# Block 1's projections in three rounded products, with its convolution branches reordered

### Which function is being tuned?

```python
mod = jax.nn.silu(c) @ w_ada[l] + b_ada[l]          # also for c_ctx
shift, scale, gate = jnp.split(mod, 3, axis=-1)
hl = rmsnorm(x, norm_g[l]) * (1.0 + scale[:, None, :]) + shift[:, None, :]
hc = rmsnorm(ctx, norm_g[l]) * (1.0 + scale_c) + shift_c      # 256 context rows
zl = jnp.split(hl @ w_in[l], PROJ_SPLITS, axis=-1)  # 4 x 256, 4 x 512, 3 x 256 columns
zc = jnp.split(hc @ w_in[l], PROJ_SPLITS, axis=-1)  # only keys and values are used
ya = short_conv_branch(zl[0], zl[1], zl[2], zl[3], conv_sc[l])   # z_b * conv3(z_c * z_h) * silu(z_g)
yb = neighbourhood_attention(heads(zl[4]), heads(zl[5]), heads(zl[6]), kc, vc, rpb[l])
yb = yb * jax.nn.silu(zl[7])
yc = conformer_branch(zl[8], zl[9], zl[10], ...)    # silu(layernorm(conv31(z_p * sigmoid(z_q)))) * silu(z_g)
y = jnp.concatenate([ya, yb, yc], axis=-1) @ w_out[l]
x = rmsnorm(x + gate[:, None, :] * y, final_g)
```

### What was edited?

All sections of block 1's input projection go over to the split form with three float32r products: x's modulated rows are split into a rounded part (in the buffer of x) and the rest, the context likewise, and the weights come in through the slots that the later blocks use. The gate row is computed as one row at the start, in `modulate` (the G steps), written to DRAM and spread over the partitions in `out1`. The bias table of the attention lay whole in x's buffer; it is now loaded for each head and query tile into one of three small buffers. In `mix1` the order of the branches becomes p and q, then the taps with two steps of the short convolution's sections (h, c, h, c, b, sg) to one tap, then mean and variance, then cg. The core of the diff:

```diff
+def pe_split_T(p, s, T, name, src, cols, ready, h=None, also=None):
+
...
+                T.all_of(ready[k] if ready and isinstance(ready[0], list) else ready)
...
+                if also:
+                    also(c, w)
...
-        s.gate = p.sb(c1, [128, D])
...
-        s.csb = s.cT[:, 0, :].rearrange("p (k c) -> p k c", k=KT)
+        s.hcp = [p.rounded(x, [128, KT, 256]) for x in (s.cT, s.aT)]
+        p.h = (tiled(p.rounded(p.xt, [128, KT, S])), tiled(p.rounded(p.hT, [128, KT, S])))
...
-                                "C.1 C.2 W.6 M.2 C.3 A.0 A.1 W.7 A.2 R.3 M.3 A.3").split()]
+                                "C.1 C.2 G.0 M.2 C.3 A.0 G.1 A.1 G.2 A.2 W.6 W.7 R.3 G.3 M.3 A.3").split()]
...
+        if step == "G":
+            w = p.weight(p.a["w_ada"][0, :, 2 * D + n * 256:2 * D + n * 256 + 256], KT, 256)
+            u = s.U["gate", n] = p.g.next()
+            T.wait_ge(*u.before)
+            T.wait_ge(*w.there)
+            mm(T, u.x[0:2, 0:256], [(cs2[:, k, :], w.w[:, k, :]) for k in range(KT)]).then_inc(*T.fill(u))
+            w.done = u.full
...
+    p.use_slots()
+    for c0 in range(1024, 1536, 128):
+        p.announce(p.a["w_in"][0][:, c0:c0 + 128], KT, 128)
...
-            V.wait_ge(*s.N.U[NT - 1, 0].free)
-            V.wait_ge(*s.Nc.U[1, 0].free)
-            for w, x in ((0, p.hT), (1, s.hcT)):
-                v.tensor_scalar(x[:, 2 * c, :], x[:, 2 * c, :], s.ab[:, c, w:w + 1], s.modT[:, c, w:w + 1],
-                                ALU.mult, ALU.add).then_inc(*V.step())
-            s.ready[2 * c].append(V.prev)
+            for N in (s.N, s.Nc):
+                for h in range(2):
+                    V.wait_ge(*N.U[N.n - 1, h].free)
+            for q in range(2):
+                k = 2 * c + q
+                for w, x in ((0, p.hT), (1, s.hcT)):
+                    v.tensor_scalar(x[:, k, :], x[:, k, :], s.ab[:, c, 2 * q + w:2 * q + w + 1],
+                                    m_of(s, c, q, w), ALU.mult, ALU.add).then_inc(*V.give(s.s_mod))
+            low_parts(p, s, V, 2 * c)
+
+
+def m_of(s, c, q, w):
+
+    return s.modT[:, c, 2 * q + w:2 * q + w + 1]
+
+
+def low_parts(p, s, L, k):
+
+    L.wait_ge(*s.s_high.at(2 * k + 2))
+    for (hi, lo), x in ((both_parts(p), p.hT), (s.hcp, s.hcT)):
+        L.e.tensor_tensor(lo[:, k, :], x[:, k, :], hi[:, k, :].bitcast(F32), ALU.subtract).then_inc(*L.step())
+    s.ready[k].append(L.prev)
+
+
+def both_parts(p):
+
+    return [x.rearrange("p k t c -> p k (t c)") for x in p.h]
 
 
 def act_modulate(p, s, A):
...
+            for k in (2 * c, 2 * c + 1):
+                A.wait_ge(*s.s_mod.at(2 * k + 2))
+                for (hi, _), x in ((both_parts(p), p.hT), (s.hcp, s.hcT)):
+                    a.activation(hi[:, k, :], x[:, k, :], ACT.Copy).then_inc(*A.give(s.s_high))
+    act_splits(p, A)
...
+        if step == "A":
+            low_parts(p, s, G, 2 * int(n) + 1)
+    pool_splits(p, G)
...
+        run(pe_split_T(p, s, T, f"q{ch}", win[:, 1024 + ch * 256:1280 + ch * 256], 256, s.ready if ch else by_rows))
+
+    def context_keys(ch, c, w):
+        u = s.U["kc", ch, c] = p.g.next()
+        T.wait_ge(*u.before)
+        for k in range(KT):
+            ins = three(T, u.x[:, 0:256], (w.block(p.high, k, 0), w.block(p.low, k, 0)), [x[:, k, :] for x in s.hcp],
+                        k == 0, k == KT - 1)
+        ins.then_inc(*T.fill(u))
+
...
+    for ch in range(2):
+        run(pe_split_N(p, s, T, f"v{ch}", win[:, 2048 + ch * 256:2304 + ch * 256], 256, s.ready,
+                       also=lambda w: context_values(ch, w)))
+    for ch in range(2):
+        run(pe_split_N(p, s, T, f"g{ch}", win[:, 2560 + ch * 256:2816 + ch * 256], 256, s.ready))
 
...
-    SP.all_of(s.ready)
-    SP.e.dma_start(s.gate[:, :], p.a["b_ada"][0, 2 * D:3 * D].partition_broadcast(128)).then_inc(s.t_gate[0], 16)
-    s.tb = p.xt[:, :, :].rearrange("p t (s c) -> p t s c", s=16)
-    SP.e.dma_start(s.tb, p.a["tb"]).then_inc(s.t_tb[0], 16)
-    p.sp_weights()
...
-    s.tb = p.xt[:, :, :].rearrange("p t (s c) -> p t s c", s=16)
+    s.tb = [p.sb(c2, [128, 9, 64]) for _ in range(3)]
+    s.t_tb = [p.expect(f"x{n % 3}") for n in range(64)]
+    s.s_bias = p.sig("bias_added")
...
+def sp_attention1(p, s, SP):
+
+    SP.all_of(s.begin)
+
+    def load(n):
+        if n < 64:
+            j, h = n // 8, n % 8
+            lo, hi = window_of(j)
+            slot = lo - 2 * j + 7
+            if n >= 3:
+                SP.wait_ge(*s.s_bias.at(n - 2))
+            SP.e.dma_start(s.tb[n % 3][:, 0:hi - lo, :], p.a["tb"][:, h, slot:slot + hi - lo, :]).then_inc(s.t_tb[n][0], 16)
+    for n in range(5):
+        load(n)
+    yield
+    for n in range(64):
+        yield
+        if n % 2 and n + 1 < 64:
+            load(n + 4)
+            load(n + 5)
+        if n + 2 < 64:
+            yield
+        if n % 8 == 7:
+            yield
+        yield
+
+
+def sp_branches1(p):
+    def section():
+        for unit in range(4):
+            yield from rest(KT - 1)
+            if unit % 2:
+                p.sp_chunks(p.nloaded + 1)
+            yield
+    yield from chain(section(), section(), both(rest(60), chain(*(section() for name in range(4))), 2.0), rest(2), section())
...
 def pe_branches1(p, s, T):
     win = p.a["w_in"][0]
-    yield from pe_gates1(p, s, T)
-    for name, c0 in (("h", 0), ("c", 512)):
-        yield from pe_section_T(p, s, T, name, win[:, c0:c0 + 256], 256, ())
-    yield
     for name, c0 in (("p", 3072), ("q", 3328)):
-        yield from pe_section_T(p, s, T, name, win[:, c0:c0 + 256], 256, ())
-
-    def gates():
+        yield from pe_split_T(p, s, T, name, win[:, c0:c0 + 256], 256, ())
+
+    def short():
+        for c in range(2):
+            for name, c0 in (("h", 0), ("c", 512)):
+                yield from pe_split_T(p, s, T, f"{name}{c}", win[:, c0 + c * 128:c0 + c * 128 + 128], 128, ())
         for name, c0 in (("b", 256), ("sg", 768)):
-            yield from pe_section_T(p, s, T, name, win[:, c0:c0 + 256], 256, ())
-    yield from both(rest(60), gates(), 1.0)
+            yield from pe_split_T(p, s, T, name, win[:, c0:c0 + 256], 256, ())
+    yield from both(rest(60), short(), 2.0)
     for h in range(2):
         u = s.U["mean", h] = p.g.next()
         T.wait_ge(*u.before)
...
+    def short():
+        for chunk in range(2):
+            def c_times_h(c, h, u):
+                V.wait_ge(*u.full)
+                V.wait_ge(*s.U[f"h{chunk}", 0, h].free)
+                v.tensor_tensor(s.t512[h], s.t512[h], u.x[:, :], ALU.mult).then_inc(*V.free(u))
+            yield from on_section_T(s, f"h{chunk}", 128, nothing)
+            yield from on_section_T(s, f"c{chunk}", 128, c_times_h)
+            x, y = s.t512b, aT[:, chunk, :]
+            V.wait_ge(*s.U[f"c{chunk}", 0, 1].free)
+            v.tensor_scalar(y, x[:, :], w3[:, 1, chunk:chunk + 1], None, ALU.mult).then_inc(*V.step())
+            V.own()
+            v.scalar_tensor_tensor(y[:, 1:S], x[:, 0:S - 1], w3[:, 0, chunk:chunk + 1], y[:, 1:S],
+                                   ALU.mult, ALU.add).then_inc(*V.step())
+            V.own()
+            v.scalar_tensor_tensor(y[:, 0:S - 1], x[:, 1:S], w3[:, 2, chunk:chunk + 1], y[:, 0:S - 1],
+                                   ALU.mult, ALU.add).then_inc(*V.give(s.s_conv))
+
         def b_times(c, h, u):
             V.wait_ge(*u.full)
+            V.wait_ge(*s.s_conv.at(2))
             v.tensor_tensor(half(aT, c, h), half(aT, c, h), u.x[:, :], ALU.mult).then_inc(*V.free(u))
         yield from on_section_T(s, "b", 256, b_times)
         V.wait_ge(*s.U["b", 1, 1].free)
...
-    yield from both(taps(), gates(), 1.0)
+    yield from both(taps(), short(), 2.0)
...
+    SP.wait_ge(*s.t_grow)
+    SP.e.dma_start(s.gate[:, :], p.gr[0].partition_broadcast(128)).then_inc(s.t_gate[0], 16)
```

More of the change, by code:

```diff
@@ L1068, in dve_modulate @@
     V.wait_ge(*p.t_const)
-    V.wait_ge(*s.s_silu.at(2))
-    v.tensor_copy(s.csb[:, :, :], s.cs[:, 0:8].unsqueeze(2).broadcast_to([128, 8, 128])).then_inc(*V.give(s.s_csb))
+    V.wait_ge(*s.t_brow)
     for step, n in START:
@@ L1090, in dve_modulate @@
             v.scalar_tensor_tensor(split(s.ab[:, c, :], 2), split(m[:, 4:8], 2), 1.0, gv, ALU.add, ALU.mult
-                                   ).then_inc(*V.give(s.s_ab))
+                                   ).then_inc(*V.step())
+        if step == "G":
+            u, cols = s.U["gate", n], slice(n * 256, n * 256 + 256)
+            V.wait_ge(*u.full)
+            v.tensor_tensor(s.grow[:, cols], u.x[0:1, 0:256], s.brow[:, cols], ALU.add).then_inc(*V.free(u))
+            s.K["grow", n] = V.prev
         if step == "A":
             V.own()
-            V.wait_ge(*s.N.U[NT - 1, 0].free)
-            V.wait_ge(*s.Nc.U[1, 0].free)
-            for w, x in ((0, p.hT), (1, s.hcT)):
-                v.tensor_scalar(x[:, 2 * c, :], x[:, 2 * c, :], s.ab[:, c, w:w + 1], s.modT[:, c, w:w + 1],
-                                ALU.mult, ALU.add).then_inc(*V.step())
```

(123 more changed lines are left out.)

57 lines of the change are left out of this document (31 added, 26 removed).

### What did one profiled run look like?

The page is one execution under the profiler, slowest core; times in us unless marked ns, Lnnn a source line. Parts: engine busy times, 40 slices in busy tenths (PEclk is TensorE's granted clock), DMA queues, the critical chain, the costliest instruction groups (busy, mean ns, idle before and its releaser), DMA issues. The chain is left out here.

```text
span 3932.7 us, 48567 instructions
## 1 busy us (share of the span) xinstructions
PE 3646.9 (93%) x20480; PEld 2916.5 (74%) x20480; DVE 1666.3 (42%) x3012; ACT 1066.1 (27%) x1986; POOL 680.4 (17%) x582
## 2 busy tenths in 40 slices
PE   8998988878978988999999999999889998899999
PEld 3586555557866656667889999998877886697789
DVE  2003446844267758923343333335544435213331
ACT  2002223233242333234231111124333232231331
POOL 0000000002221102113421111114411122221352
PEclk9999999989988989999999999999999999999999
DMA  6101000021100101214421111102111121111342
GB/s 241 32 32 54 22 11 1 1 99 64 51 22 22 37 31 54 62 46 142 129 76 44 51 47 44 54 33 76 34 46 49 38 57 39 47 44 46 97 153 102
DMA packets 228890, 229.08 MB, mean 58 GB/s; under 512 B 11696, under 2 KB 185920, under 8 KB 228544
## 3 DMA queue, kind: packets, MB, share of 16 engines
q1 hardware_dynamic: 214848, 200.79, 16.9%
q10 hardware_dynamic: 13824, 25.17, 1.7%
HBM read 188.18 MB, written 37.75 MB: 57 GB/s over the span
## 5 line engine op out<-in xcount | busy, mean ns | idle before, releaser
L356 PE MATMUL pg<-t,t 128*128 128x256 f32 (+1 forms) x7896 | 1491.9, 344 | 56.7 <-ACT t L776 18.1
L356 PEld LDWEIGHTS pg<-t,t 128*128 128x128 f32 x7896 | 1196.9, 194 | 266.4 <-issue 83.1
L356 PE MATMUL pg<-t 128*128 128x256 f32 (+4 forms) x5506 | 1194.4, 371 | 38.3 <-ACT t L1588 11.4
L356 PEld LDWEIGHTS pg<-t 128*128 128x128 f32 (+2 forms) x5506 | 843.9, 193 | 247.7 <-issue 138.9
L522 POOL TENSOR_TENSOR t<-t,t 128x1024 fp32r<-128x1024 f32 x136 | 323.4, 2387 | 1163.6 <-ACT t L514 1163.4
L356 PEld LDWEIGHTS po<-t 128*128 128x128 f32 (+2 forms) x2694 | 365.2, 193 | 72.5 <-issue 33.9
L356 PE MATMUL po<-t 128*128 128x64 f32 (+5 forms) x2694 | 393.1, 296 | 12.6 <-DVE t L1374 8.9
L368 PE MATMUL pg<-t 128*128 128x128 f32 x1160 | 187.1, 294 | 150.6 <-DVE t L2393 22.0
L368 PEld LDWEIGHTS pg<-t 128*128 128x128 f32 x1160 | 143.7, 150 | 236.3 <-issue 98.9
L356 PE MATMUL po<-t,t 128*128 128x512 f32 (+2 forms) x1512 | 299.5, 349 | 3.7 <-DVE t L854 2.8
L356 PEld LDWEIGHTS po<-t,t 128*128 128x128 f32 (+1 forms) x1512 | 235.5, 190 | 46.1 <-issue 7.7
(11 more groups left out here) (385 smaller groups left out, 2641.5 us busy)
## 6 DMA issues: line engine op xcount, KB each, us to landing
t<-in_w_in_dram SPq DMA_DIRECT2D x100, 512.0 KB, 4.3
t<-in_w_ff_dram SPq DMA_DIRECT2D x32, 1024.0 KB, 5.4
gates_between<-t ACTq DMA_DIRECT2D x96, 256.0 KB, 2.2
t<-gates_between SPq DMA_DIRECT2D x96, 256.0 KB, 2.9
t<-in_w_in_dram SPq DMA_DIRECT2D x15, 1024.0 KB, 5.4
t<-in_w_ada_dram SPq DMA_DIRECT2D x12, 1024.0 KB, 9.7
t<-in_x_dram SPq DMA_DIRECT2D x16, 512.0 KB, 9.9
x_between<-t SPq DMA_DIRECT2D x16, 512.0 KB, 2.6
```

Source lines behind the costliest of these rows:

```text
L356: ins = T.e.matmul(out, a, b, start=start and i == 0, stop=stop and i == n - 1, skip_group_check=True)
```

### How long did it take before?

| | us |
|---|---|
| median of 3 runs (3924.76 to 3932.01) | 3930.4 |
| profiled execution: time / its span | 3934.01 / 3932.7 |
| TensorE busy in the span | 3646.9 (93%) |
| VectorE / ScalarE / GpSimd busy | 1666.3 (42%) / 1066.1 (27%) / 680.4 (17%) |
| first product of `project1` begins | 58.5 |
| `mix1` begins | about 307 |
| last transpose of the attention of `mix1` | 777 |
| first product of `out1` begins | 847.7 |
| mean granted TensorE clock, share of full | 0.963 |

### Did it help?

The edit saved 0.54% of the run time.

The kernel after took 3906.36 us (median, 3900.27 to 3917.47) against 3930.4 before, each the median of five executions: a ratio of 0.9946, 95% interval 0.9929 to 0.9964. It is faster by 24 us; the prediction was 3850, with a range from 3800 to 3898. The profiled execution has a span of 3902.7 us against 3932.7.

The account below looks back on a forecast made before the run. The prediction took block 1 as bound by TensorE in the projections and by TensorE and VectorE in turn in the mixing stage. Its terms, -43 - 64 + 25 + 2 (output stage) = -80 us, gave 3850 us, range 3800 to 3898.

Parts of the forecast that it names:

- Projections, forecast -43: Block 1's projection stage: rounded triples replace 128 float32 products of 512 columns and 320 of 256, saving 23 + 20 = 43 us.
- Mixing stage, forecast -64: Block 1's mixing stage: cheaper products 40 us, removed gate products 14, new order 30, less 20 given back: net 64 us saved.
- 224 products save 40 us, the gate's 32 leave (14 us): Mixing stage: 224 products made cheaper save 40 us of TensorE time, and removing the gate's 32 products saves 14 us.
- The 20 us that the prediction gave back: Mixing stage: the attention's chain (scores, bias, maximum, exp, transposes) has less filler to hide behind in in-order engines, costing 20 us.
- The order, forecast -30: Mixing stage: one tap to two steps evens VectorE and TensorE and leaves fewer steps after the attention, saving 30 us.
- Start, forecast +25: Before the first projection product: 14 us for gate products plus 11 us for the last row blocks and first weights.
- The second term: Start: last row blocks must be rounded and subtracted, and GpSimd prepares them and the first weights before the first product: 11 us.
- The first: Start: four gate products of 3.6 us each add 14 us on a TensorE that is already nearly the path.
- The way to a slower kernel: Mixing stage: stalls on per-head bias loads and weight splits cost each of 64 attention units 2 us, about 3960 us; slower: 0.04.

### Why was the prediction wrong?

The kernel became faster, as forecast, but by 24 us in place of 80. Block 1 gained 41.9 us in the projections, where TensorE is busy without a gap, and 25.9 us in the mixing stage, and lost 39.5 us at the start. The main cause of the miss is that the mixing stage is not bound by TensorE's work: with a third of each branch product left out there, 53 us of work, it became only 12.4 us shorter. That stage missed its forecast by 38 us, and the start missed its own by 14.5, which one misplaced wait of 15.7 us more than covers.

**Projections, forecast -43, measured -41.9.** The prediction priced a float32 product at 0.86 us for 512 columns and 0.43 for 256, and the three rounded products at 0.68 and 0.37. This was right. A dense run of 84 rounded matmuls of 512 columns took 19.75 us, 0.235 each, so 0.705 for three; the step's price was 0.025 too low and the stage still came out as forecast. TensorE shows no idle time there, before and after:

```profile
200.00:250.00 50.00, 50.00 (x233) 44.02 (x232) 3.18 (x8) 2.68 (x7) 0.00 (x0) 1.00 0.07 22
200.00:250.00 50.00, 50.00 (x416) 49.87 (x416) 3.71 (x9) 7.46 (x13) 9.52 (x4) 1.00 0.16 43
```

These are the same 50 us of the kernel before and of the kernel after, with TensorE busy in all of them and its clock at 1.00 of full speed.

**Mixing stage, forecast -64, measured -25.9.** The step that failed is the plain subtraction of TensorE's time: "224 products save 40 us, the gate's 32 leave (14 us)". To the 54 us it added 30 for the order and gave back 20 for the attention's chain. TensorE was busy for some 44 us of every 50 while the attention ran, which looks like a bound, but each of the strict programs waits for the others in turn. Scores need the bias and maximum of VectorE, then the exp of ScalarE, before TensorE can transpose; the branches' accumulators are emptied in the same order; and every eighth unit TensorE waits for the gating of the attention's output. In the kernel after, that last wait alone is 19.1 us in six pieces (15.1 in six before). Filler taken out between these points is not time gained.

The clean test is the third product: left out of the branches, 53 us of work gave 12.4 by the stage's trace, and 31 (give or take 18) by whole times. Beside the attention 45 us of it gave 4.7; after the last scores, where TensorE runs the last section alone, 7.5 us gave 7.6.

The step from float32 to three rounded products shows the same less sharply. With the order of the kernel after but float32 products and the gate's products still there, the stage took 518.6 us, and in the kernel after 514.5, so some 35 to 50 us of work less (14 for the gate, 0.1 to 0.155 for each of 224 products) gave 4. The first of these two executions was 18.8 us below its kernel's median, and by whole times it may be some 12. The kernel after also rounds and subtracts weights in this stage and loads the bias piece by piece, which the other doesn't. The 20 us that the prediction gave back was of the right kind and too small: against 54 - 20 = 34 us forecast for the cheaper and removed products, between 4 and 12 came.

The work that was taken away went two ways, into idle time and into a lower clock. Over the mixing stage (for the kernel before, the reordered float32 kernel, the kernel after, and the one with two products):

| | stage, us | TensorE busy | TensorE idle | granted clock |
|---|---|---|---|---|
| before | 540.4 | 459.1 | 81.3 | 0.92 |
| before, new order alone | 518.6 | 448.8 | 69.8 | 0.95 |
| after | 514.5 | 424.5 | 90.0 | 0.88 |
| after, two products | 502.1 | 392.0 | 110.2 | 0.84 |

From the third row to the fourth 53 us of work went, but only 32.5 us of busy time and 12.4 us of the stage: 20 us became idle, and some 20 us (53 less 32.5, an estimate) stayed in the busy time, since the rest ran more at the lower of TensorE's two clock levels. The prediction has no term for this. The records show the lower level after several of the idle stretches: eight transposes took 1.97 us after 11.4 us of idle at the start, and 1.09 us without it, and in the rows below four matmuls of 512 columns take 3.75 us after an idle stretch and 1.94 later on. Whether an unchanged clock would have given those 20 us to the stage was not tested.

**The order, forecast -30, measured -21.8 by itself.** The direction was right and the size too large. The new order alone, in float32, shortened the mixing stage by 21.8 us in the one trace there is, 16.6 of it up to the last scores, and the whole kernel by 14 us (5 to 24), a ratio of 0.9964. The ratio of two steps of the short convolution's sections to one tap is part of it: with one to one in the kernel after, the stage was 11.9 us longer. The shorter tail gave little (89.4 to 84.3 us), and the chain of mean and variance, in which each engine waits for the other, did not vanish; it moved in among the last attention units, where idle times of 4 to 6 us now stand in TensorE's timeline of the kernel after (L1648 is the squares, L1451 a copy of a turned tile):

```profile
752.05 3.75 PE L357 MATMUL pg<-t 128*128 128x512 f32 x4 [4.41 <-ACT t L1648]
...
757.46 1.94 PE L357 MATMUL pg<-t 128*128 128x512 f32 x4
764.64 3.75 PE L357 MATMUL pg<-t 128*128 128x512 f32 x4 [5.25 <-ACT t L1648]
...
776.46 2.79 PE L357 MATMUL po<-t 128*128 128x64 f32 x12 [5.68 <-ACT t L1451]
```

**Start, forecast +25, measured +39.5.** One term was missing, and another was in the sum for the wrong reason. Missing: the diff puts a wait for the 4 KB row of the gate's bias at the head of VectorE's program, and that load is issued behind x, the context and four weights. VectorE's first operation of the kernel after:

```profile
27.57 0.75 DVE L601 TENSOR_SCALAR t<-t 128x1024 f32<-128x1024 f32 x1 [27.57 <-DMA t<-in_b_ada_dram]
```

With that wait moved to the first use of the row, the start was 15.7 us shorter and the whole kernel took 3892.1 us, a ratio to before of 0.9891 against 0.9946. The rest, 23.8 us, is near the forecast 25, which was 14 for the four gate products on TensorE and 11 for the last row blocks and the first weights. The second term was right: from TensorE's last modulation step to the first projection product it is 11.3 us where it was 0.3. The first came out by luck. That last step begins 12.75 us later than before (70.98 against 58.23), but not for the gate products: leaving them out as well changed the start by 0.8 us, some 2.6 without the copy that took their place. They run under the splitting of the row blocks, which costs VectorE, ScalarE and GpSimd 6.5 us for each pair of blocks and stands ahead of that step in VectorE's order. VectorE's four modulating operations take 4.17 us beside a GpSimd subtraction and 2.18 alone, and the first of them, 0.81 us alone, takes 2.40. The Trainium skill, "SBUF — State Buffer", section "Who interferes with whom", says that these two engines share one pair of ports, and that where both need it, the one that issues first holds it for the whole instruction. The trace agrees: with the wait moved, a GpSimd subtraction ran from 57.03 to 59.49 us, and the operation of 2.40 us, issued behind it at 57.65, ended at 60.05.

**Suspects that fell.** The per-head bias loads did not stall the attention: in the stage's waits the only one put down to that load is VectorE's first, and its longest part is time before there was anything to add. The first turn of the stage did come later, 7.84 us of idle against 3.27 before. With ScalarE's rounding of the weights made narrow there, the stage took 2.3 us less, no more than two traces of one program differ by. GpSimd's share is open, as no run measured it. What a stage with the mean and variance held back behind the attention would take was not run either. The way to a slower kernel that the prediction named, 2 us more for each of the 64 attention units, would be 128 us and 3978 on its forecast of 3850, not its 3960; in fact the stretch from first to last scores became 11.9 us shorter.

### What carries over to other kernels?

Before a cheaper product is subtracted from a time, ask whether the engine works without a gap in that stage: in the stage where TensorE was busy 50 us of 50 the forecast held within 3%, and where it was busy 44 of 50 in step with two other engines, 45 us less work gave 5. Taking a third of the work away shows which of the two a stage is, and cutting the stage at the last scores showed that it was both, one after the other: full price behind them, a tenth of it ahead. With the work taken away the engine's granted clock fell too, from 0.88 to 0.84, and of the 53 us as much stayed in its busy time as became idle. In programs that run strictly in order, a wait belongs at the first use of what it waits for, however small the load: here 4 KB issued behind 9 MB of other loads cost 15.7 us. And when operands are split on other engines, price that chain as its own path: here it, and not the added products, set the start.

### What did the hardware show beyond that?

A rounded matmul of 512 columns took 0.235 us in a dense run and one of 256 columns 0.122 (0.125 in groups of 48), so a triple takes 0.82 of the float32 product's 0.86 us at 512 columns and 0.85 of its 0.43 us at 256: three rounded products save only a sixth of one float32 product. Between attention steps a triple took mostly 0.77 to 0.88 us and a float32 product 0.91 to 0.96. A VectorE tensor_scalar over 1024 float32 elements for each partition took 0.81 us, and 2.40 beside a GpSimd subtraction.
